# Moving router work from GpSimd to ScalarE and VectorE, and reordering the start, in a two-layer decoder step

## The chip, the core and the metric

The kernel runs on one core of a Trainium2 chip. TensorE (PE), VectorE (DVE), ScalarE (ACT), GpSimd (POOL) and SyncE (SP) each work through a queue of their own; SP and POOL issue the transfers (DMAs). The metric is the device time of one execution in microseconds, the median of several runs.

## The reference, cut to what matters

A step of a two-layer decoder on 256 prompt rows and 8 sample rows (264 in all) of width 1024. Each layer is conditioned by six vectors, computed from `c`; layer 0 has a gated MLP (`a_w_in`, `a_w_s`, `a_w_out`), layer 1 differential attention in its place, and both end with a mixture of 16 experts of which each row takes two.

```python
def ada_mod(c, w, b):
    m = jnp.einsum('bd,de->be', jax.nn.silu(c), w) + b
    return jnp.split(m[:, None, :], 6, axis=-1)
...
for l in range(DEPTH):
    sh1, sc1, g1, sh2, sc2, g2 = ada_mod(c, p['ada_w'][l], p['ada_b'][l])
    h = x * (1 + sc1) + sh1
    out, v_a = chunk_gmlp(h, p['a_w_in'][l], p['a_ln_g'][l], p['a_ln_b'][l],
                          p['a_w_s'][l], p['a_b_s'][l], p['a_w_out'][l])
    x = layer_norm(DEEPNORM_ALPHA * x + (1 + g1) * out, p['ln_g'][l, 0], p['ln_b'][l, 0])
    h = x * (1 + sc2) + sh2
    f = moe(h, p['router_w'], p['router_bias'], p['moe_w_gate'][l], p['moe_w_up'][l], p['moe_w_down'][l])
    x = layer_norm(DEEPNORM_ALPHA * x + (1 + g2) * f, p['ln_g'][l, 1], p['ln_b'][l, 1])
```

## The kernel before, in words

Everything is kept with features on the partitions (`xT`, `hT`, `yT`: 128 x 8 x 264). Weights pass through a ring of six slots of 2 MB (`wring`), loaded by SP in program order; a slot is loaded again when its last reader is done. The order of work on every engine is written by hand, one program for each engine, tied by semaphores.

**Start.** `ada_tile` (L516) multiplies one tile of 512 conditioning columns (all 1024 rows, so pieces of 2 KB in memory) with `cT`: eight matmuls into the four quadrants of one PSUM bank. ACT copies the bank out (`rows`, L1264), `ada_turn` (L448) sums the quadrants and turns them to columns, DVE adds the bias (`mod_rows`, L1604). Tiles 0 to 3 give shift and scale of layer 0, tile 4 half of the gate. Between them PE turns the input rows `x` (L445), then the mixing weights `ws`, which POOL loads at its start (L1197) and masks. DVE then forms `hT` (`modulate`, L1610 to L1616).

**Dense projections** run in three products of rounded halves: high source x high tile, low source x high tile, high source x low tile. ACT rounds (`tile_split`, L1301; `source_split`, L1288), DVE subtracts for the low halves (L1630, L1639), PE multiplies (`project`, L414). The first, `a_w_in`, has four tiles of 96 matmuls; its first group waits for a low source piece before every sixth matmul.

**Router.** `norm_modulated` (L1696, L1698) makes `hT` in four pairs of chunks. For each pair ACT rounds `hhi` (L1358) and POOL subtracts `hlo` (L1231); POOL then applies the affine of the norm, `xT` (L1235). PE computes logits (L589), DVE the selection, a chain of some fifty small instructions (L1830 to L1891), with an Exp on ACT in it. PE counts rows by expert (`small(parts)`, L448), turns `hhi` and `hlo` to rows (L425), which ACT copies out (L1274), and gathers the rows of each expert by a matmul with a selection (L414 with `pick_rounded`). The experts (L658, L670, L688) follow, with 6 MB of weights each.

## Time and profile before

| what | value |
|---|---|
| median of 3 runs | 1177.98 us (1177.28 to 1179.3) |
| profiled execution | 1181.51 us, its span 1179.6 us, mean granted PE clock 0.899 |
| PE busy | 1001.9 us (85%) |
| DVE busy | 500.4 us (42%) |
| ACT busy | 289.8 us (25%) |
| POOL busy | 36.3 us (3%) |
| DMA | 361.67 MB, mean 307 GB/s |
| chain that ended last | PE 59%, DVE 18%, DMA 12%, SP queue 4%, ACT 3%, issue 3% |

A share of busy time is a mean over stages with different limits. The chain that ended last is followed back from the last instruction, at each step to what released it; its rows give a start and a length in microseconds from the start of the span. The timeline rows give, after the instruction, the idle time of the engine before it and what ended it.

### The profile page before, as it was taken

Reading aid. Unit: us, or ns where it says so; the run is one execution under the profiler, and the core shown is the slowest. Engines: PE = TensorE matmul, PEld = TensorE weight load, DVE = VectorE, ACT = ScalarE, POOL = GpSimd, SP = SyncE. Lnnn points to the kernel's source line nnn. Section 1 sums busy time; section 2 is a strip of 40 time slices with the busy share of each in tenths; the row PEclk is TensorE's granted clock in tenths of the full one; section 3 lists DMA queues with packets and bytes.
Section 4 is the critical chain, followed back from the end, with each engine's and each line's share of the span. In section 5 each row is a group of like instructions: output and inputs, shape, how many; then the busy total and the mean of one; then the engine's idle time right before and its main releaser. Section 6 shows DMA issues by size and latency. Waiting matters only on the chain.

```text
span 1179.6 us, 14918 instructions
## 1 busy us (share of the span) xinstructions
PE 1001.9 (85%) x5754; PEld 589.6 (50%) x5754; DVE 500.4 (42%) x910; ACT 289.8 (25%) x495; POOL 36.3 (3%) x53
## 2 busy tenths in 40 slices
PE   2899798999999998799967656588879999999994
PEld 1597584733333344589843334247656333333443
DVE  0433637311111112747759997935374111111125
ACT  1243225311111111453221122134153111111111
POOL 2000003000000000000000000000040000000000
PEclk9699799899999998799977777777888999999997
DMA  9965836199999999752779987984621999999940
GB/s 317 387 249 180 320 144 227 59 414 427 428 429 428 429 428 390 268 214 84 269 277 430 407 332 273 343 298 147 244 109 69 430 428 428 428 428 429 427 207 37
DMA packets 62224, 361.67 MB, mean 307 GB/s; under 512 B 4754, under 2 KB 4947, under 8 KB 45396
## 3 DMA queue, kind: packets, MB, share of 16 engines
q1 hardware_dynamic: 60900, 357.27, 75.8%
q0 software_dynamic: 1264, 3.59, 0.9%
q8 instruction: 38, 0.62, 0.2%
q14 instruction: 22, 0.18, 0.0%
HBM read 357.57 MB, written 3.28 MB: 306 GB/s over the span
## 4 chain that ended last, share of the span: by engine, by line
PE 59%; DVE 18%; DMA 12%; SPq 4%; ACT 3%; issue 3%; DVEq 0%; ACTq 0%
PE gu L658 17%; PE pj L414 15%; PE gu L670 7%; DMA wring<-in_moe_w_up 7%; PE pj L688 4%; DVE reg L2087 4%; DVE wring L2084 4%; DMA wring<-in_ada_w 4%; PE gu L483 4%; PE tb L448 3%; PE pj L516 3%; PE tb L692 2%; SPq L1149 2%; SPq L1147 1%; PE tb L445 1%
## 5 line engine op out<-in xcount | busy, mean ns | idle before, releaser
L658 PE MATMUL gu<-wring,ws 128*64 128x512 f32 x1056 | 235.2, 598 | 3.2 <-DMA wring<-in_moe_w_up 3.2
L1950 DVE TENSOR_TENSOR tokB<-tokB,tb 128x256 f32<-128x256 f32 x33 | 13.9, 421 | 343.1 <-ACT tokB L1398 343.1
L658 PEld LDWEIGHTS gu<-wring,ws 128*64 128x64 f32 x1056 | 76.2, 137 | 158.5 <-issue 153.3
L670 PE MATMUL gu<-wring,tokB 128*64 128x512 f32 x528 | 119.2, 592 | 0.0
L1387 ACT ACTIVATE tokB<-gu 128x512 f32<-128x512 f32 x33 | 35.5, 1075 | 312.1 <-PE gu L658 312.1
L670 PEld LDWEIGHTS gu<-wring,tokB 128*64 128x64 f32 x528 | 39.3, 137 | 74.3 <-issue 74.3
L2084 DVE TENSOR_TENSOR wring<-wring,tokB 128x2048 f32<-128x2048 f32 x32 | 73.1, 2284 | 5.2 <-ACT tokB L1264 3.1
L516 PE MATMUL pj<-wring,cT 128*32 128x512 f32 x384 | 58.9, 741 | 19.1 <-DMA wring<-in_ada_w 19.1
L1264 ACT ACTIVATE reg<-pj 128x264 f32<-128x264 f32 (+1 forms) x85 | 35.8, 422 | 158.7 <-PE pj L414 90.2
L414 PE MATMUL pj<-yT_rounded,wlo 128*128 128x264 f32 x256 | 74.3, 290 | 0.0
L2087 DVE TENSOR_REDUCE reg<-wring 128x32 f32<-128x2048 f32 x32 | 73.1, 2286 | 1.1
L688 PE MATMUL pj<-reg 64*128 64x256 f32 x528 | 65.9, 389 | 4.8 <-ACT reg L1393 1.4
L688 PEld LDWEIGHTS pj<-reg 64*128 64x128 f32 x528 | 48.6, 186 | 18.1 <-ACT reg L1393 13.2
L414 PEld LDWEIGHTS pj<-yT_rounded,wlo 128*128 128x128 f32 x256 | 50.0, 195 | 0.0
L1393 ACT ACTIVATE reg<-gu 128x512 f32<-128x512 f32 x33 | 19.7, 597 | 85.7 <-PE gu L670 85.7
L414 PE MATMUL pj<-tok_rounded,wlo 128*128 128x264 f32 x128 | 37.9, 296 | 0.0
L885 PE MATMUL pj<-wring,reg 128*32 128x512 f32 x256 | 36.4, 693 | 0.6 <-DMA wring<-in_cache_v 0.6
L1630 DVE TENSOR_TENSOR wlo<-wring,half_reg 128x2048 fp32r<-128x2048 f32 x10 | 22.9, 2289 | 29.5 <-ACT half_reg L1301 29.5
L692 PE MATMUL tb<-reg 64*32 64x512 f32 x132 | 34.6, 601 | 0.0
L516 PEld LDWEIGHTS pj<-wring,cT 128*32 128x32 f32 x384 | 11.4, 124 | 43.4 <-issue 27.8
L414 PE MATMUL pj<-hT_rounded,half_reg 128*128 128x264 f32 x96 | 28.8, 299 | 2.2 <-DVE u_rounded L1639 2.2
L863 PE MATMUL gu<-ws,yT 128*128 128x128 f32 x96 | 22.9, 428 | 7.0 <-ACT ws L1487 7.0
(368 smaller groups left out, 1622.5 us busy)
## 6 DMA issues: line engine op xcount, KB each, us to landing
wring<-in_moe_w_gate SPq DMA_DIRECT2D x33, 2048.0 KB, 13.5
wring<-in_moe_w_up SPq DMA_DIRECT2D x33, 2048.0 KB, 17.9
wring<-in_moe_w_down SPq DMA_DIRECT2D x33, 2048.0 KB, 20.0
wring<-in_ada_w SPq DMA_DIRECT2D x24, 2048.0 KB, 13.1
wring<-in_cache_k SPq DMA_DIRECT2D x64, 512.0 KB, 5.6
wring<-in_cache_v SPq DMA_DIRECT2D x64, 512.0 KB, 6.0
wring<-in_a_w_in SPq DMA_DIRECT2D x4, 2048.0 KB, 19.9
wring<-in_a_w_out SPq DMA_DIRECT2D x2, 2048.0 KB, 16.5
```

What stands on the lines that cost most here:

```text
L414: m = pe.matmul(out, lhsT, rhs, start=(j == 0), stop=(j == len(pairs) - 1))
L483: m = pe.matmul(st[which][:, :], kst[:, K_ONE:K_ONE + P], src[:, k, :], start=(k == 0), stop=(k == C - 1))
L516: m = pe.matmul(bank[32 * j:32 * j + 32, 0:512], cT[:, k, :], w[:, k, :], start=(half == 0), stop=(half == 1))
L658: m = pe.matmul(gu[0][SPAN * i:SPAN * (i + 1), :], xe64[:, s // 3, k, :], both[i][:, k, :], start=(k == 0), stop=(k == C - 1))
L670: m = pe.matmul(gu[1][SPAN * h:SPAN * (h + 1), :], aT64[:, k, :], w[:, k, 512 * h:512 * (h + 1)], start=(k == 0), stop=(k == FB - 1))
L688: pe.matmul(pj[2 * h + c // 2][:, TP * (c % 2):TP * (c % 2 + 1)], yrows[rows, c * P:(c + 1) * P], puts[rows, odd, 0:TP], start=(first and ...
L692: m = pe.matmul(sample_bank[32 * h:32 * (h + 1), :], puts[rows, odd, TP:PUT], yrows[rows, :], start=first, stop=last, skip_group_check=True)
L885: m = pe.matmul(pj[2 + n][32 * p:32 * p + 32, :], sW[:, s % 4, 4 * k + p, :], wring[:, slot, p * D + n * 512:p * D + (n + 1) * 512], start ...
L1264: act.activation(dst, bank[0:rows, 0:n] if n < 512 or rows < P or len(dst.shape) == 2 else bank[:, :].rearrange("p (f n) -> p f n", n=dst. ...
L1387: act.activation(atok.rearrange("p (f m) -> p m f", f=FB), gu[0][:, :].rearrange("p (m f) -> p m f", f=FB), ACT.Copy).then_inc(a_ready, 1)
L2084: link(dve.tensor_tensor(keys.rearrange("p (g n) -> p g n", g=2), keys.rearrange("p (g n) -> p g n", g=2), qbc[:, s % 2:s % 2 + 1, :].to_b ...
L2087: i = dve.tensor_reduce(sS[:, s, g0:g0 + 2, :].rearrange("p g x -> p (g x)").unsqueeze(2), keys.rearrange("p (x d) -> p x d", d=HD), AX.X, ...
```

## The change

Four parts. (1) The first four conditioning tiles are loaded as four wide tiles, each 256 rows of all 2048 columns (pieces of 8 KB); `wide_rows` accumulates them into one bank, whose quadrant n holds columns 512n onwards, so that one copy, four plain transposes and four adds follow the last tile. Tile 4 and the turn of `ws` move into and behind the `a_w_in` projections, and POOL's loads wait for the fourth wide tile. (2) The first group of `a_w_in` takes the sixteen products with the high source first and the eight with the low source last; DVE makes the low source after the first low tile, as before, and `ws` copies move behind the tile splits. (3) `hlo` is subtracted by DVE, at three places of the router's chain, and `xT` is made by ACT with Identity, two chunks behind each `hhi`. POOL keeps its two memsets. (4) The counts of earlier experts are added to `pos` by DVE and no longer by three matmuls; only the last two count matmuls wait for the copy of `ncol`.

```diff
-                            if first and h == 0 and f == 0 and j % 6 == 0:
+                            if j < 2 * C and j % 4 == 0:
+                                pe.wait_ge(source_high, sg_.add())
+                            if j >= 2 * C and j % 2 == 0:
                                 pe.wait_ge(source_low, sl.add())
...
+                        if first and h == 0 and f == 0:
+                            group(P, T, [(w[:, k, :], xh[:, k, :]) for k in range(C) for w in (hi, lo)]
+                                  + [(hi[:, k, :], xl[:, k, :]) for k in range(C)], split)
...
-            ada_tile(0, 0, 0)
-            ada_tile(0, 1, 1)
+            def wide_rows(i):
+                loaded(i)
+                w = wring[:, i, :].rearrange("p (j n) -> p j n", j=2)
+                for j in range(2):
+                    for n in range(4):
+                        m = pe.matmul(pj[0][32 * n:32 * n + 32, :], cT[:, 2 * i + j, :], w[:, j, n * 512:(n + 1) * 512],
+                                      start=(i == 0 and j == 0), stop=(i == 3 and j == 1))
...
-            ada_turn(0, 0)
-            for n in range(2, 4):
-                ada_tile(0, n, n)
-                ada_turn(0, n - 1)
-            ada_turn(0, 3)
+            wide_rows(3)
+            pe.wait_ge(pj_evac, g.n)
+            small([((P, P * c, P), tr(mrows[:, c * P:(c + 1) * P])) for c in range(4)])
...
+            for n, s in enumerate((5, 4, 0, 1)):
+                if n == 3:
+                    ada_tile(0, 4, 2)
+                project(s, "a_in", n == 0)
+            at["uv"] = g.n
             pe.wait_ge(ws_masked, 1)
             for q in range(2):
                 small([((P, c * P, P), tr(ws[:, 4 * q + c, :])) for c in range(4)])
-            ada_tile(0, 4, 4)
-            for n, s in enumerate((5, 0, 1, 2)):
-                project(s, "a_in", n == 0)
...
+            first_rows = a["ada_w"][0].rearrange("(i j p) n -> i p j n", i=4, j=2)[:, :, :, 0:4 * 512]
...
+            pool.wait_ge(slot_in[3], 16)
             pool.dma_start(ws[:], a["a_w_s"][0].rearrange("g i j -> i g j")).then_inc(small_in, 16)
...
-                for p in range(4):
-                    two = slice(2 * p, 2 * p + 2)
-                    pool.wait_ge(mod_high, 4 * l + p + 1)
-                    i = pool.tensor_tensor(hlo[:, two, :], hT[:, two, :], hhi[:, two, :].bitcast(F32), ALU.subtract)
-                i.then_inc(hlo_ready, 1)
-                for k in range(C):
-                    i = pool.tensor_scalar(xT[:, k, 0:TP], yT[:, k, 0:TP], vT[:, g0 + k:g0 + k + 1], vT[:, b0 + k:b0 + k + 1],
-                                           ALU.mult, ALU.add)
-                i.then_inc(xt_ready, 1)
...
                     act.activation(hhi[:, 2 * p:2 * p + 2, :], hT[:, 2 * p:2 * p + 2, :], ACT.Copy).then_inc(mod_high, 1)
+                    for k in range(2 * p, 2 * p + 2):
+                        i = act.activation(xT[:, k, 0:TP], yT[:, k, 0:TP], ACT.Identity, bias=vT[:, b0 + k:b0 + k + 1],
+                                           scale=vT[:, g0 + k:g0 + k + 1])
+                i.then_inc(xt_ready, 1)
...
+                def low(p):
+                    two = slice(2 * p, 2 * p + 2)
+                    dve.wait_ge(mod_high, 4 * l + p + 1)
+                    return dve.tensor_tensor(hlo[:, two, :], hT[:, two, :], hhi[:, two, :].bitcast(F32), ALU.subtract)
+                low(0)
+                low(1)
                 empty(dve.tensor_copy(lgT[:], batch()[0:NE, 0:T]))
+                low(2)
...
+                first = nrow[:, NE:2 * NE]
+                dve.tensor_tensor(pos[:, 0:2, :], bank[:, 0:2 * NE].rearrange("p (j e) -> p j e", e=NE),
+                                  first.unsqueeze(1).to_broadcast([P, 2, NE]), ALU.add)
```

The first PE instructions, up to the first projection. Before (`wring` tiles x `cT` are the conditioning columns, `tokB` and `tok` the input rows, `ws` the mixing weights):

```order
L516 MATMUL pj<-wring,cT 32x512 x16
L445 MATMUL tb<-kst,tokB 128x128 x16
L445 MATMUL tb<-kst,tok 128x8 x8
L448 MATMUL tb<-kst,reg 128x9 x4
L516 MATMUL pj<-wring,cT 32x512 x8
L448 MATMUL tb<-kst,reg 128x9 x4
L516 MATMUL pj<-wring,cT 32x512 x8
L448 MATMUL tb<-kst,reg 128x9 x8
L445 MATMUL tb<-kst,ws 128x128 x8
L516 MATMUL pj<-wring,cT 32x512 x8
```

and now:

```order
L547 MATMUL pj<-wring,cT 32x512 x24
L445 MATMUL tb<-kst,tokB 128x128 x16
L445 MATMUL tb<-kst,tok 128x8 x8
L547 MATMUL pj<-wring,cT 32x512 x8
L445 MATMUL tb<-kst,reg 128x128 x4
```

Three tiles now stand ahead of the turn of the input rows, one behind; the sixteen turning matmuls (L448) became four transposes; `ws` and the fifth tile are gone from here.

DVE in the router, from the last pair of `hT` to the Exp (`reg<-hT,mod_high` is the subtraction that makes `hlo`). Before:

```order
L1698 TENSOR_SCALAR hT<-yT,lim 128x256 x2
L1604 SCALAR_TENSOR_TENSOR mT<-tb,adabT 128x36
L1830 COPY rs<-tb 16x264
L1832 COPY lg<-tb 128x32
L1833 COPY lg<-tb 8x16
L1774 TENSOR_REDUCE one<-lg 128x3
L1838 TENSOR_TENSOR lg<-lg,one 128x48
L1774 TENSOR_REDUCE one<-score 128x3
```

and now:

```order
L1718 TENSOR_SCALAR hT<-yT,lim 128x256 x2
L1624 SCALAR_TENSOR_TENSOR mT<-tb,adabT 128x36
L1862 TENSOR_TENSOR reg<-hT,mod_high 128x528 x2
L1866 COPY rs<-tb 16x264
L1862 TENSOR_TENSOR reg<-hT,mod_high 128x528
L1869 COPY lg<-tb 128x32
L1870 COPY lg<-tb 8x16
L1802 TENSOR_REDUCE one<-lg 128x3
L1875 TENSOR_TENSOR lg<-lg,one 128x48
L1862 TENSOR_TENSOR reg<-hT,mod_high 128x528
L1802 TENSOR_REDUCE one<-score 128x3
```

Two subtractions stand ahead of the copy of the logits, one behind it, one between the request for the Exp and the use of its answer.

PE at the count of rows by expert (`key` marks each row's two experts, `ncol` holds the counts). Before:

```order
L448 MATMUL tb<-kst,key 16x1 x3
L448 MATMUL tb<-kst,ncol 128x16
L448 MATMUL tb<-key,kst 128x16
L448 MATMUL tb<-kst,ncol 128x16
L448 MATMUL tb<-key,kst 128x16 x2
L448 MATMUL tb<-kst,ncol 8x16
L448 MATMUL tb<-key,kst 8x16 x3
L448 MATMUL tb<-kst,ncol 128x16 x2
```

and now:

```order
L448 MATMUL tb<-kst,key 16x1 x3
L448 MATMUL tb<-key,kst 128x16 x3
L448 MATMUL tb<-key,kst 8x16 x3
L448 MATMUL tb<-kst,ncol 128x16 x2
```

Three of eleven matmuls are gone, and six of the eight that stay stand ahead of the wait for `ncol`.

## Rows read from the trace of the kernel before

**Rows 1.** The chain that ended last, whole run, in order of time: start us, length us, what.

```profile
17.31 20.97 DMA wring<-in_ada_w
38.32 3.64 PE pj L516 x16
41.97 3.51 PE tb L448 x16
51.40 2.20 DVE wlo L1630
54.36 48.32 PE pj L414 x384
103.47 3.66 PE gu L483 x16
```

**Rows 2.** The same chain, 40 to 60 us, not merged.

```profile
48.04 0.18 DVE hT L1610
```

**Rows 3.** Timeline of the start: start us, us, instruction [idle before <-releaser].

```profile
24.93 1.92 PE L516 MATMUL pj<-wring,cT 128*32 128x512 f32 x16 [1.85 <-DMA wring<-in_ada_w]
...
49.13 1.91 ACT L1301 ACTIVATE half_reg<-wring 128x2048 fp32r<-128x2048 f32 x1 [6.44 <-DMA wring<-in_a_w_in]
...
53.52 2.56 DVE L1639 TENSOR_TENSOR hT_rounded<-hT,yT_rounded 128x528 fp32r<-128x528 f32 x4
```

**Rows 4.** Stretches: busy us of each engine, then PE clock, DMA share, GB/s.

```profile
14.00:38.00 24.00, 14.43 (x88) 6.62 (x88) 3.19 (x7) 1.79 (x3) 1.09 (x1) 0.91 1.05 386
240.00:380.00 140.00, 138.65 (x712) 53.55 (x714) 21.51 (x53) 20.75 (x31) 0.00 (x0) 1.00 1.01 428
206.00:228.00 22.00, 19.62 (x145) 18.80 (x146) 9.52 (x40) 10.43 (x22) 0.00 (x0) 0.84 0.23 87
```

**Rows 5.** Timeline of DVE in layer 0's router.

```profile
187.16 0.74 DVE L1698 TENSOR_SCALAR hT<-yT,lim 128x256 f32<-128x256 f32 x2
...
190.26 2.58 DVE L1698 TENSOR_SCALAR hT<-yT,lim 128x256 f32<-128x256 f32 x2
...
193.60 1.76 DVE L1698 TENSOR_SCALAR hT<-yT,lim 128x256 f32<-128x256 f32 x2
...
201.29 0.50 DVE L1851 TENSOR_TENSOR pair<-pair 128x12 f32<-128x12 f32 x1
...
201.91 0.17 DVE L1853 TENSOR_TENSOR pair<-pair 128x12 f32<-128x12 f32 x1
```

**Rows 6.** Timeline of POOL in the same stretch.

```profile
189.95 2.74 POOL L1231 TENSOR_TENSOR reg<-hT,mod_high 128x528 f32<-128x528 f32 x2 [3.19 <-ACT mod_high L1358]
...
197.40 4.38 POOL L1235 TENSOR_SCALAR xT<-yT,vecT 128x256 f32<-128x256 f32 x8
```

**Rows 7.** Timeline of PE, logits of layer 0.

```profile
190.38 1.96 PE L589 MATMUL tb<-hT,rw 128*16 128x264 f32 x8
...
195.41 1.06 PE L589 MATMUL tb<-hT,rw 128*16 128x264 f32 x4 [1.46 <-DVE hT L1698]
```

**Rows 8.** Timeline of PE, logits of layer 1.

```profile
862.14 2.84 PE L589 MATMUL tb<-hT,rw 128*16 128x264 f32 x12
866.81 1.06 PE L589 MATMUL tb<-hT,rw 128*16 128x264 f32 x4 [1.83 <-DVE hT L1698]
```

**Rows 9.** Timeline of DVE and POOL in layer 1's router.

```profile
860.35 3.06 DVE L1698 TENSOR_SCALAR hT<-yT,lim 128x256 f32<-128x256 f32 x2
...
860.99 0.97 POOL L1226 MEMSET sample_low<- 128x1024 f32 x1
```

**Rows 10.** ACT by line and shape, whole run: count | busy us, mean ns | idle before.

```profile
L1264 ACT ACTIVATE reg<-pj 128x264 f32<-128x264 f32 x72 | 28.1, 391 | 90.2 <-PE pj L414 90.2
...
L1358 ACT ACTIVATE mod_high<-hT 128x528 fp32r<-128x528 f32 x8 | 4.9, 638 | 8.3 <-DVE hT L1698 8.3
```

**Rows 11.** The chain that ended last, end of layer 0's router.

```profile
207.38 3.89 PE tb L448 x22
...
212.35 2.86 ACT tokens_low L1274 x3
```

More of the change, by code:

```diff
@@ L1311, in projected @@
                             tile_split()
-                    if t == 0 and between:
-                        between()
+                    if between and t in between:
+                        between[t]()
             def square(src):
@@ L1334, in _ @@
             act.activation(crow, crow, ACT.Silu).then_inc(c_silu, 1)
-            for n in range(4):
-                rows(0, n)
+            evac(mrows[:, 0:512], n=512)
             tile_split()
@@ L1339, in _ @@
             tile_split()
-            rows(0, 4)
-            projected(abT, ACT.Gelu_apprx_tanh)
+            projected(abT, ACT.Gelu_apprx_tanh, between={2: lambda: rows(0, 4)})
             act.wait_ge(pool_own, 1)
@@ L1440, in _ @@
             answer(lams[0:1, 2:4], lams[0:1, 0:2], ACT.Exp)
-            projected(cqT, ahead=True, scale=HD ** -0.5, between=lambda: rows(1, 4))
+            projected(cqT, ahead=True, scale=HD ** -0.5, between={0: lambda: rows(1, 4)})
             tile_split()
@@ L1732, in _, with low_source @@
             empty(dve.tensor_copy(xT[:, :, TP:T], batch()[:, 0:128].rearrange("p (c r) -> p c r", r=16)[:, :, 0:NB]))
+            bank = batch()[:, :].rearrange("p (c n r) -> p n c r", c=4, n=4)
             for n in range(4):
-                mod_rows(0, n)
-            for q in range(2):
-                empty(dve.tensor_copy(wsT[:, 4 * q:4 * q + 4, :], batch()[:, :].rearrange("p (c t) -> p c t", c=4)))
+                i = dve.scalar_tensor_tensor(mT[:, 4 * n:4 * n + 4, :], bank[:, n, :, 0:NR], float(n // 2),
+                                             adabT[:, 4 * n:4 * n + 4].unsqueeze(2).to_broadcast([P, 4, NR]), ALU.add, ALU.add)
+            empty(i)
             last_empty()
+            def low_source(p):
+                two = slice(2 * p, 2 * p + 2)
+                dve.wait_ge(source_high, sh.add())
+                dve.tensor_tensor(hR[:, two, :], hT[:, two, :], yR[:, two, :].bitcast(F32), ALU.subtract).then_inc(source_low, 1)
             modulate(0, 8, True)
             tile_split()
-            source_split("a_in", hT)
+            for p in range(4):
+                low_source(p)
             tile_split()
@@ L1745, in _ @@
                 tile_split()
+            for q in range(2):
+                empty(dve.tensor_copy(wsT[:, 4 * q:4 * q + 4, :], batch()[:, :].rearrange("p (c t) -> p c t", c=4)))
             mod_rows(0, 4)
```

48 lines of the change are left out of this document (30 added, 18 removed).

## The prediction

> **What bounds the kernel now.** I read the chain of waits first, because it says which engine's time is the kernel's time, and then the timeline at the places that the change touches. The chain at the start [rows 1, 2] runs through four things. First the transfer of the fourth conditioning tile (17.31 to 38.3), then PE's eight matmuls on it (3.64) and the turns behind it (3.51), then `hT` on DVE from 48.04 on and the first low tile at 51.40, and from 54.36 to 102.7 the `a_w_in` projections without a gap. Everything that brings 54.36 forward brings the end forward; everything that is put into the 48.32 of the projections pushes it back. The tile of `a_w_in` that ACT must round first landed at 49.13, when ACT had waited 6.44 for it [rows 3], so the transfers are no more than a step behind. They are the slow party: from 14 to 38 us the DMA engines are full at 386 GB/s with pieces of 2 KB, while in the expert stage pieces of 16 KB run at 428 [rows 4].
>
> In the routers the chain runs through DVE. There the same pair of scalings takes 0.74 in one place and 2.58 or 1.76 in the next, and a 12-element operation 0.50 in place of 0.17 [rows 5]. The long rows lie where POOL is at `hlo` or `xT` (189.95 to 192.7, 197.40 to 201.8), and they end when it ends [rows 6]. In layer 1 a pair even takes 3.06 [rows 9]. So DVE waits for POOL without a semaphore between them, and the chain pays for it.
>
> What a router gains reaches the end. Before the experts the DMA engines are nearly idle (87 GB/s from 206 to 228), afterwards they are full [rows 4]; their end is the first release of a slot plus the bytes, and that release shifts with the router.
>
> **The start.** The four tiles are 8.39 MB. From the two rates I work out a fixed part and a part per byte for each piece, and get 421 GB/s for 8 KB, an estimate: 21.7 becomes 19.9, a gain of 1.8. POOL's loads (1.1 MB) leave this stretch, at 386 GB/s 2.8. The fourth tile thus lands near 33.7, not 38.3. PE is then late by itself: the third wide tile lands at about 28.7, its matmuls take 1.92 at the full clock or 3.64 at the lower one [rows 3, 1], the 24 small transposes of the input rows some 3.5 (sixteen small ones take 3.51 in rows 1), so the fourth begins at 34 to 37 and ends near 37.7. A copy by ACT, four transposes and four adds bring `hT` to begin at about 41 (39.5 to 43), not 48.04.
>
> The first `a_w_in` tile lands 5.4 after the fourth wide tile (2.10 MB at 386), plus up to 2.8 for POOL's loads, which now run beside it: 39 to 42. ACT rounds it in 1.91, so by 43.9. `hT` needs 3.36 (48.04 to 51.40) and ends at 44.4, the low tile takes 2.2, and PE starts at 46.6. The low source (2.56 for four [rows 3]) is no longer ahead of it, since sixteen products with the high source come first. I add 0.3, because POOL's masking of `ws` may now fall beside `hT`: 46.9, that is 7.4 earlier than 54.36.
>
> Against that, two pieces of PE work lose their cover. The fifth tile and the turn of `ws` stood where PE was waiting for `hT`; now they cost 1.92 and about 1.0 (half of the 1.8 that eight of the sixteen in rows 1 take, at the full clock) inside or behind projections that have no gap. The statistics that began at 103.47 wait for them. The start gives 7.4 - 2.9 = **4.5**; with `hT` at 43 and a late masking 2.0, with both early 6.4. SP issues the same transfers; the next tiles have tens of microseconds.
>
> **The routers.** Without POOL the pairs of `hT` come every 1.5 (0.74 and the multiplication ahead of it), the last at about 192.5. Then PE is the limit: sixteen logit instructions from 190.38 at 1.96 for eight end at 194.3, not at 196.5 [rows 7], a gain of 2.2. In layer 1 they start at 862.14 and end at 866.0, not at 867.9 [rows 8]: 1.8.
>
> DVE pays for `hlo` at 0.64 each. Two fit before the logits (192.8 to 194.1). The third fills a wait of 0.4 for transposes and adds 0.25; the fourth stands in the 0.3 in which DVE waits for the Exp and adds 0.35. Together they cost 0.6. The five stretched operations between 199.2 and 201.8 give back 0.3 each, 1.5. At the counts [rows 11], 22 instructions in 3.89 become 16, which is 1.06 less, but DVE adds two sums of 0.2 and a wait; ACT's copies end at 215.21, and DVE's selection as late, so I take 0.8.
>
> ACT takes `xT`: no row shows Identity with a scale and a bias per partition; the nearest is a copy of 264 columns at 0.39, above it one of 528 at 0.64 [rows 10]. Eight of these are 3.1 (at most 5.1). ACT waited 8.3 for DVE in these two places, 4.1 per layer, so I price them at nothing; it ends near 194.6 and the Exp is wanted at 196.3. At the upper value the Exp would be 1 to 2 late.
>
> Layer 0: 2.2 - 0.6 + 1.5 + 0.8 = 3.9. Layer 1: 1.8 - 0.6 + 1.5 + 0.8 = 3.5. Together **7.4**; without the gain at the logits 3.4, with `hlo` wholly hidden and the counts at their full value 9.5.
>
> POOL's two memsets stay. In layer 1 they end at 862.0, beside a scaling that is held until 863.0 [rows 9]. The Trainium skill, SBUF — State Buffer, "Who interferes with whom", has it that any GpSimd instruction locks the shared port against a DVE scaling of this kind, and one that only writes does not lock it against a sum of two SBUF operands. By it a scaling in layer 1 could still wait up to 1.9; as the logits are bound by PE there until 866.0, the sum stays as it is.
>
> The sum is 4.5 + 7.4 = 11.9. The profiled execution took 1181.5 (span 1179.6), 3.5 above the median of the three runs; I take the 11.9 from the median, 1177.98, and get **1166.1**.
>
> **The rivals.**
> 1. The larger pieces are no faster. Then 1.8 goes: 1167.9. For it: the 421 is interpolated. Against it: 428 with pieces of 16 KB [rows 4]. The Trainium skill, DMA: Bandwidth & Descriptors, "Where 436 GB/s comes from", puts the limit of loads from HBM at about 358 GB/s, whatever the piece; by that rule the 386 would already be at the limit and the result 1167.9. The 428 here speaks against it. Chance 0.10.
> 2. PE starts no earlier, since POOL's loads and the `a_w_in` tile meet, or the turns are as long as before. Then only the 2.9 remain: 1178 - 7.4 + 2.9 = 1173.5. For it: ACT already waited 6.44 for that tile. Against it: a whole tile and 1.1 MB are gone from ahead of it. Chance 0.10.
> 3. ACT takes POOL's place: `xT` takes 0.9 each and the Exp of both layers comes some 3 late. Then a router gives 0.8 in place of 3.7: 1172. Against: rows 10. Chance 0.07.
> 4. The change does not do what it says: DVE's long rows are not POOL's doing. Then neither 2.2, 1.8 nor 1.5 come, the routers give 0.4 together, and the time is 1173.1. Against it: long rows begin and end with POOL's. Chance 0.05.
> 5. Slower: the projections stay at PE's lower clock. The same conditioning matmuls take 3.64 or 1.92, a factor of 1.9 [rows 1, 3]; a projection matmul takes 0.126 (48.32 over 384) and would take 0.24. From 105 of the 384 on the gain is gone; with half of them it is 1188. For it: in the start PE is granted the lower clock while it works with short waits. Against it: `a_w_in` follows a wait of PE in the kernel before as well, and got the full clock. Chance 0.05.
>
> **How the numbers follow.** The forecast has 0.63; its own bounds are 1162 to 1173 (5.4 to 15.9 less). A measurement can tell 0.2%, 2.4 us, from no change. Rivals 2 to 4 end 4 to 6 under the old time, and I let a quarter of their 0.22 fall within 0.2%. So 0.90 for faster, 0.05 for the same, 0.05 for slower. The range 1161.5 to 1173.5 takes in the bounds and rivals 1 to 4 nearly whole and leaves out rival 5.
>
> **What would show it.** The first projection matmul at 46 to 48; 1.9 of conditioning matmuls within the projections, and `ws` turned behind them. No DVE scaling over 1 us in layer 0's router, no 12-element row near 0.5, POOL with two memsets alone. The logits' end set by PE's own rate; the Exp waiting for DVE, not DVE for it by more than 0.7. A stall at the Exp, a first projection after 50, or long DVE rows with an idle POOL would show me wrong.

## The result, and the profile after

| | kernel before | changed kernel |
|---|---|---|
| median, first comparison | 1177.63 us (4 runs) | 1159.33 us (4 runs, 1154.28 to 1161.88) |
| ratio, 95% interval | | 0.9837 [0.9806, 0.9869] |
| the same two kernels once more (e5) | 1179.47 us (11 runs) | 1157.86 us (6 runs), 0.9823 [0.9796, 0.9851] |
| profiled execution | 1181.51 us, span 1179.6, PE clock 0.899 | 1159.84 us, span 1158.1, PE clock 0.908 |
| POOL busy | 36.3 us | 17.9 us |

The change is worth 18 to 22 us; the forecast was 11.9, in a range that ended at 1161.5. The direction was right, the size was too small. Where the time went is read from the same chain as in [rows 1]. The chain of waits of the changed kernel, whole run, in order of time (start, length, what):

```profile
6.16 18.40 DMA wring<-in_ada_w
40.70 36.90 PE pj L414 x288
79.46 11.88 PE pj L414 x96
...
93.68 3.66 PE gu L489 x16
...
99.19 3.77 PE gu L489 x16
...
131.53 23.65 PE pj L414 x192
```

The projections begin at 40.70 and not at 54.36: 13.7 earlier, where the forecast had 7.4. They are no longer one block: the fifth conditioning tile stands between 77.6 and 79.46. The statistics behind them (L489, L483 before) begin at 93.53 in place of 103.33 in the timeline (93.68 and 103.47 in the chain), 9.8 earlier (forecast 4.5), so 3.9 of the lead are spent inside (forecast 2.9).

The start itself, in the timeline of PE, ACT and DVE (start, busy us, instruction, and in brackets the idle time before it and what ended it):

```profile
11.83 3.64 PE L547 MATMUL pj<-wring,cT 128*32 128x512 f32 x16 [3.73 <-DMA wring<-in_ada_w]
...
24.60 3.23 PE L547 MATMUL pj<-wring,cT 128*32 128x512 f32 x16 [4.29 <-DMA wring<-in_ada_w]
...
31.23 1.92 PE L547 MATMUL pj<-wring,cT 128*32 128x512 f32 x16
...
35.09 0.17 DVE L1630 TENSOR_TENSOR hT<-xT,mT 128x16 f32<-128x16 f32 x1
...
35.42 1.91 ACT L1318 ACTIVATE half_reg<-wring 128x2048 fp32r<-128x2048 f32 x1 [1.61 <-DMA wring<-in_a_w_in]
...
38.37 2.28 DVE L1650 TENSOR_TENSOR wlo<-wring,half_reg 128x2048 fp32r<-128x2048 f32 x1
...
40.70 0.59 PE L414 MATMUL pj<-yT_rounded,half_reg 128*128 128x264 f32 x1 [6.18 <-DVE wlo L1650]
```

GpSimd's loads are issued from 29.85 on, so the fourth wide tile has landed there; the forecast had 33.7. PE uses it at 31.23, when the input rows are turned. `hT` begins at 35.09 (48.04 in [rows 2]; forecast 41), the first weight tile has landed at 35.42 (49.13 in [rows 3]; forecast 39 to 42). Then DVE alone is the limit: `hT` until 38.37, the low half of the tile until 40.6. PE's wait of 6.18 ends with that low half (`wlo`), no longer with a low source.

The pieces of 8 KB move at the rate that was hoped for. Stretch between the first and the third wide tile (busy us of each engine; then PE clock, DMA share, GB/s):

```profile
11.83:24.60 12.77, 7.28 (x32) 1.25 (x33) 0.00 (x0) 0.00 (x0) 0.00 (x0) 0.97 1.02 414
```

414 here, 386 in [rows 4]. The forecast's estimate was 421. The Trainium skill, DMA: Bandwidth & Descriptors, "Where 436 GB/s comes from", would have held this at about 358 (the first rival); the measurement decides, against that rule. Another page of the Trainium skill, Perfetto Trace Analysis, "Roofline", says that a single active core may draw more than that share, up to about 435 from its 16 engines; the 414 agree.

The router of layer 0, the same places as [rows 5] and [rows 7], and the Exp:

```profile
177.81 0.73 DVE L1718 TENSOR_SCALAR hT<-yT,lim 128x256 f32<-128x256 f32 x2
...
177.93 3.73 PE L611 MATMUL tb<-hT,rw 128*16 128x264 f32 x16
...
181.86 1.08 ACT L1376 ACTIVATE xT<-yT,vecT 128x256 f32<-128x256 f32 x2
...
182.96 1.28 ACT L1296 ACT_TABLE_LOAD   x1
...
183.19 0.21 DVE L1875 TENSOR_TENSOR lg<-lg,one 128x48 f32<-128x48 f32 x1
...
184.26 0.24 ACT L1296 ACTIVATE score<-lg 128x48 f32<-128x48 f32 x1
...
184.53 0.20 DVE L1802 TENSOR_REDUCE one<-score 128x3 f32<-128x48 f32 x1 [0.52 <-ACT score L1296]
```

The long scalings are gone (0.73 where 2.58 and 1.76 stood), the sixteen logit matmuls run without a gap. But ACT's `xT` takes 1.08 for two, not 0.78, and the Exp comes when ACT gets to it, not when DVE is ready: DVE had the input of the Exp ready at 183.4, ACT was free at 184.26, and DVE waits 0.52. Between ACT's last piece, which ends at 182.94, and the Exp stands the load of the Exp's table, 1.28, which the forecast did not name; in the kernel before it ended before the input was ready.

Layer 1, POOL's memsets (the first of two is shown) beside DVE's scaling:

```profile
840.01 0.97 POOL L1253 MEMSET tokens_high<- 128x1024 f32 x1
840.26 2.08 DVE L1718 TENSOR_SCALAR hT<-yT,lim 128x256 f32<-128x256 f32 x2
...
842.05 3.73 PE L611 MATMUL tb<-hT,rw 128*16 128x264 f32 x16
```

The pair next to the two memsets takes 2.08 in place of 0.74. That is the case that the prediction weighed with the Trainium skill, SBUF — State Buffer, "Who interferes with whom": a GpSimd instruction of any kind holds up a DVE scaling. The row agrees with the rule, and the logits are bound by PE all the same (3.73 for sixteen, no gap).

How the lead grows, from the start of the same instruction in both profiled executions:

| up to | before | after | lead |
|---|---|---|---|
| first projection | 54.36 | 40.70 | 13.7 |
| first statistics | 103.33 | 93.53 | 9.8 |
| second statistics, layer 0 | 178.45 | 166.00 | 12.5 |
| first turn of expert activations, layer 0 (`tokB`, L704) | 240.20 | 224.57 | 15.6 |
| query projection | 494.02 | 477.52 | 16.5 |
| second statistics, layer 1 | 847.73 | 827.52 | 20.2 |
| first turn of expert activations, layer 1 | 910.67 | 886.37 | 24.3 |
| end of the span | 1179.6 | 1158.1 | 21.5 |

From the second statistics to the experts the lead grows by 3.2 in layer 0 and 4.1 in layer 1: 7.3, forecast 7.4. The 4.1 is firm: this stretch of layer 1 takes 58.6 to 58.9 in every profile with the router of the change. In layer 0 the same instructions take 56.3 to 59.1 (58.57 here, 61.75 before), so the 3.2 could as well be 2.7 or 5.5. Between the first and the second statistics it grows by 2.7, which the forecast did not have at all (e4). The rest, 3.7 from the query projection to layer 1 and 2.8 lost at the end, lies where there is hardly an edit; e5 shows how far such stretches move by themselves.

### The profile page after: what moved, and what is told of

Same layout as the page of the kernel before. It is cut to its first block, busy times and chain, and to the rows that moved or that the text cites. A ratio compares the mean times of both kernels' runs of the same rounds, so it can differ in the third digit from the quotient of the medians.

```text
span 1158.1 us, 14827 instructions
## 1 busy us (share of the span) xinstructions
PE 987.4 (85%) x5714; PEld 574.3 (50%) x5714; DVE 496.1 (43%) x918; ACT 295.3 (25%) x508; POOL 17.9 (2%) x29
## 3 DMA queue, kind: packets, MB, share of 16 engines
q0 software_dynamic: 1264, 3.59, 0.9%
## 4 chain that ended last, share of the span: by engine, by line
PE 63%; DVE 16%; DMA 10%; ACT 4%; SPq 3%; issue 3%; DVEq 0%; ACTq 0%
PE gu L684 19%; PE pj L414 15%; PE gu L696 8%; DMA wring<-in_moe_w_up 6%; PE pj L714 4%; DVE reg L2127 4%; DVE wring L2124 4%; PE gu L489 3%; PE pj L522 3%; DMA wring<-in_ada_w 3%; PE tb L448 3%; PE tb L718 2%; SPq L1176 2%; ACT reg L1413 1%; SPq L1174 1%
## 5 line engine op out<-in xcount | busy, mean ns | idle before, releaser
L522 PE MATMUL pj<-wring,cT 128*32 128x512 f32 x320 | 46.4, 705 | 8.9 <-DMA wring<-in_ada_w 8.6
L414 PE MATMUL pj<-pick_rounded,tokens_high 128*128 128x264 f32 x96 | 26.7, 312 | 4.3 <-ACT tokens_low L1291 4.3
L414 PE MATMUL pj<-hT_rounded,half_tokB 128*128 128x264 f32 x96 | 27.3, 284 | 0.0
L704 PEld LDWEIGHTS tb<-kst,tokB 128*128 128x128 f32 x132 | 13.8, 141 | 27.0 <-issue 25.1
```

The costliest lines, as they stand in the source:

```text
L414: m = pe.matmul(out, lhsT, rhs, start=(j == 0), stop=(j == len(pairs) - 1))
L522: m = pe.matmul(bank[32 * j:32 * j + 32, 0:512], cT[:, k, :], w[:, k, :], start=(half == 0), stop=(half == 1))
```

## The experiments

The theory after the result: (a) GpSimd's early loads cost the start far more than their bytes; (b) the order "high source first" is taken by all five dense projections, not only by the first, and gives 2 to 3 us in all; (c) the routers gained as forecast, and ACT's `xT` gives some of it back. Rivals stand with each run. Each is the changed kernel with one edit, e14 is the kernel before with one edit. A kernel's median has an interval of about 0.3% (3.5 us), so steps of 1 or 2 us are read in the stretches of the profile. The last two columns are starts on PE, in us of the profiled run; they are 11.83 and 40.70 in the changed kernel, 19.44 and 54.36 in the kernel before.

| run | median us | ratio to before, interval | first tile used | first projection |
|---|---|---|---|---|
| e1 all loads of GpSimd early | 1164.11 | 0.9872 [0.9850, 0.9895] | 18.14 | 47.80 |
| e2 `ws` and `bsb` early | 1164.42 | 0.9886 [0.9860, 0.9912] | 17.94 | 47.15 |
| e3 narrow tiles | 1161.19 | 0.9856 [0.9833, 0.9880] | 12.28 | 45.04 |
| e4 order of splits as before | 1162.23 | 0.9850 [0.9826, 0.9874] | 12.04 | 42.31 |
| e5 changed kernel again | 1157.86 | 0.9823 [0.9796, 0.9851] | 11.89 | 41.70 |
| e6 input rows earlier | 1158.22 | 0.9822 [0.9799, 0.9846] | 11.81 | 40.66 |
| e7 two `xT` pieces later | 1154.75 | 0.9782 [0.9752, 0.9812] | 12.07 | 41.60 |
| e8 e6 and e7 | 1152.56 | 0.9767 [0.9742, 0.9792] | 12.12 | 40.66 |
| e9 `ws` early | 1162.35 (one run) | | 15.00 | 44.63 |
| e10 `bsb` early | 1155.35 (one run) | | 14.12 | 43.77 |
| e11 narrow tiles, loads later | 1159.20 | 0.9835 [0.9794, 0.9876] | 12.19 | 45.93 |
| e12 router as before | 1161.27 | 0.9853 [0.9819, 0.9887] | 11.82 | 41.02 |
| e13 `ws`, `bsb` on SyncE's queue | 1160.37 | 0.9835 [0.9796, 0.9874] | 15.20 | 45.01 |
| e14 before, loads wait | 1181.09 | 1.0013 [0.9991, 1.0034] | 12.06 | 55.89 |

### GpSimd's loads: e1, e2, e9, e10, e13

```diff
 e1:
-            pool.wait_ge(slot_in[3], 16)
 e2 (in e9 only the first load stands ahead of the wait, in e10 only the second):
-            pool.wait_ge(slot_in[3], 16)
             pool.dma_start(ws[:], ...)
             pool.dma_start(bsb[:], ...)
+            pool.wait_ge(slot_in[3], 16)
 e13:
+            sp.dma_start(ws[:], ...).then_inc(big_in, 16)
+            sp.dma_start(bsb[:], ...).then_inc(big_in, 16)
             first_rows = a["ada_w"][0]...
```

> Edit: the changed kernel without GpSimd's wait for the fourth wide tile, so that its small loads start with the span as they did before. Theory (what the forecast priced at 2.8 us by bytes is in truth held up by the thousands of very small pieces of these loads): the first row transposes go back from 6.1 to about 11 us, the first conditioning tile is used at 17 to 19 instead of 11.8, the first projection starts at 46 to 48 instead of 40.7, and the whole is 5 to 7 us above the changed kernel, near 1165. Rival (only their 1.1 MB count): the first projection starts at 43 to 44, the whole is 2 to 3 us above the changed kernel, near 1162.

> Edit: the changed kernel with the two large loads of GpSimd (ws and bsb, the most bytes, pieces of 512 bytes) issued ahead of its wait, while those with pieces of 4 to 64 bytes (ws00, router weights, biases) stay behind it. If the number of very small pieces is what held up the start, this costs no more than the bytes do: first projection at 42.5 to 43.5, first row transposes at 6 to 8. If the bytes of ws and bsb, or their own queue, are what held it up, the first projection starts at 45 to 48 as in the run with every load early.

> Edit: the changed kernel with the load of ws alone (512 KB in 1024 pieces of 512 bytes) ahead of GpSimd's wait for the fourth wide tile. With ws and bsb ahead of it the first wide tile was used at 17.9 and the first projection came at 47.2, against 11.8 and 40.7. If it is the small pieces that cost, ws has nearly all of it: first wide tile at 16.5 to 18, first projection at 45.5 to 47. If the bytes cost, each load has half: 14.5 to 15.5, projection at 43 to 45. If it is the 128-fold reading of one 4 KB row by bsb: 12 to 13, projection at 41 to 42.5.

> Edit: the same with the load of bsb alone (512 KB in 128 pieces of 4 KB, all read from the same row) ahead of the wait. If small pieces cost: first wide tile at 12 to 13.5, first projection at 41 to 43. If bytes: 14.5 to 15.5 and 43 to 45. If the one row read 128 times: 16.5 to 18 and 45.5 to 47.

> Edit: the changed kernel with ws and bsb loaded by SyncE's queue, ahead of the first wide tile, and only the tiny loads left to GpSimd behind its wait. If 1.05 MB cost their bytes (2.5 us at the stream's 421 GB/s), the first wide tile is used at 14 to 15 and the first projection starts at 43 to 44.5, against 17.9 and 47.2 from GpSimd's queue. If they cost the same 6 us on any queue: 17 to 18.5 and 46.5 to 48.

e1 bears theory (a) out: the first tile is 6.3 late, the first projection 7.1 (6.1 against e5), the median 5 to 6. The rows that SyncE had issued ahead of every tile come late as well: PE turns them at 12.34, in the changed kernel at 6.09. e2 then takes the reason away that I had for it: the thousands of tiny pieces (`ws00`, router weights) are not needed, `ws` and `bsb` alone make the first tile 6.1 late and the projection 6.45. e9 and e10 say that neither is special: 512 KB in pieces of 512 bytes delay the first tile by 3.2, 512 KB in pieces of 4 KB by 2.3 (14.12, just under the reading by bytes). So it goes mostly by bytes, as the second of their three readings had it, with one reserve: until the first tile is used, the trace counts the load of either run on GpSimd's queue as 128 packets of 4 KB, so that the two differ less than was meant. And the price is two and a half times that of the bytes: 1.05 MB are 2.5 us at 421 GB/s, and the first tile is 6.1 late. e13 finds the other factor, the queue: 15.20 and 45.01, just past the ends of what the bytes were to ask. There SyncE also issues the first tile 1.1 later (5.26 in place of 4.16, behind the two loads), while in e2 it issues it at 4.16 as in the changed kernel; so what is late in e2 is the transfer, not its issue. Stretch from the start to the first use of the first wide tile, e13 (columns as above):

```profile
0.00:15.20 15.20, 1.55 (x10) 1.25 (x11) 1.18 (x7) 2.34 (x2) 0.85 (x5) 1.00 0.79 281
```

and e2, with PE's first turn of rows and first use of the tile:

```profile
13.04 0.53 PE L445 MATMUL tb<-kst,tok 81*128 81x81 f32 x2 [13.04 <-DMA tok<-in_ada_b]
...
17.94 3.22 PE L547 MATMUL pj<-wring,cT 128*32 128x512 f32 x16 [2.88 <-DMA wring<-in_ada_w]
...
0.00:17.94 17.94, 1.55 (x11) 1.25 (x12) 1.19 (x7) 2.34 (x2) 2.35 (x7) 1.00 0.87 324
```

In the changed kernel 11.83 us at 271 GB/s make 3.21 MB until the first tile is used. In e13 15.20 at 281 make 4.27 MB: just 1.06 more, the two loads and nothing else, and 3.4 us. In e2 17.94 at 324 make 5.81 MB: 2.6 more, although the loads are the same. While the first tile still lacked its last pieces, 1.5 MB more of the tiles behind it had been moved than in the changed kernel. The 48 KB of `ada_b`, issued ahead of every tile, are first used at 13.04 in e2 and at 6.39 in e13. I infer from these bytes and times that loads on a second queue hold up some pieces of a transfer while others work ahead on what nobody waits for yet, and a transfer counts only when its last piece has landed. Which of the 16 DMA engines were late, the profile (their mean) does not show. The Trainium skill, DMA: Bandwidth & Descriptors, "Queues, rings and completion order", has each engine alternate between the queues that have work for it; the 1.5 MB agree with that, but do not prove it.

### Is it the wait alone? e14

```diff
 kernel before:
+            pool.wait_ge(slot_in[3], 16)
             pool.dma_start(ws[:], a["a_w_s"][0].rearrange("g i j -> i g j")).then_inc(small_in, 16)
```

> Edit: the kernel before with one line of the change alone: GpSimd's loads wait for the fourth conditioning tile. Theory: the row transposes begin at 6 to 6.5 instead of 11.1, the first conditioning tile is used at 12 to 12.5 instead of 19.4, and the first projection starts at 47 to 49 instead of 54.4 (its weight tile, and its turn of ws, which now waits for the late load, are next): 5 to 7 us faster than before. Rival: ws is turned on PE ahead of the fifth conditioning tile there, so its late arrival (mask done at 44 to 46) holds PE and the gain is 2 us or less.

The rival won, and by more than it asked. The first tile is used 7.4 earlier (12.06), as the theory has it, and the first projection 1.5 later. PE, ACT and DVE in the timeline of e14:

```profile
46.83 1.97 PE L445 MATMUL tb<-kst,ws 128*128 128x128 f32 x8 [7.12 <-POOL ws L1214]
...
47.93 1.91 ACT L1302 ACTIVATE half_reg<-wring 128x2048 fp32r<-128x2048 f32 x1 [11.01 <-DMA wring<-in_a_w_in]
...
49.56 0.18 DVE L1611 TENSOR_TENSOR hT<-xT,mT 128x16 f32<-128x16 f32 x1
```

PE waits 7.12 for POOL's mask of `ws`, whose load now comes late, and DVE's copies of the turned `ws` stand ahead of `hT` (49.56, before 48.04). The first weight tile, too, landed only at 47.93, behind the fifth conditioning tile. From such a landing to the projection e3 takes 4.3 (40.75 to 45.04), so without the wait for `ws` the projection could hardly have come before 52, 2 earlier than in the kernel before (an estimate from these rows). So the wait on GpSimd brings its 7 us only together with the rest of part 1 of the change, which moves `ws` and the fifth tile behind the first projection. The wait alone gives nothing; the moves without the wait were not tried in the kernel before.

### The wide tiles: e3, e11

```diff
 e3 and e11 (the narrow loads, `rows` and `mod_rows` follow suit):
-            wide_rows(0)
-            wide_rows(1)
-            wide_rows(2)
+            ada_tile(0, 0, 0)
+            ada_tile(0, 1, 1)
...
-            wide_rows(3)
+            ada_turn(0, 0)
+            for n in range(2, 4):
+                ada_tile(0, n, n)
+                ada_turn(0, n - 1)
+            ada_turn(0, 3)
 e11 besides:
-            pool.wait_ge(slot_in[3], 16)
+            pool.wait_ge(slot_in[5], 16)
```

> Edit: the changed kernel with the first 2048 conditioning columns read again as four tiles of 512 columns with the turns between them; the loads of GpSimd still wait for the fourth tile. Theory: of the 13.7 us that the first projection came earlier about 6 to 7 belong to GpSimd's loads, about 1 to the order of the split products, and the rest, 5 to 6, to the wide tiles (larger pieces 2, the three turns, now one, 3 to 4). First projection at 45.5 to 47, the whole 5 us above the changed kernel. Rival: the wide tiles are worth nearly all of it: first projection at 51 or later. Other rival: they are worth only the 1.8 us of the larger pieces: first projection at 42 to 43.

> Edit: the changed kernel with the four narrow conditioning tiles and the turns of before, and GpSimd's loads held until the first weight tile has landed, instead of the fourth conditioning tile. Theory: with narrow tiles the first projection came 4.3 us later (45.0), not by the turns (hT was done at 38.9, against 38.4) but because the first weight tile landed at 40.7 instead of 35.4, with GpSimd's loads in its way; held back, it lands near 37 and the first projection comes at 41 to 42. Rival: the pieces of 2 KB alone make the weight tile late: it lands at 40 or later and the projection stays at 44 to 45.

e3 fell just under the lower end (45.04), but my account of it was wrong: the turns cost nothing there. e3, DVE and ACT:

```profile
35.59 0.17 DVE L1630 TENSOR_TENSOR hT<-xT,mT 128x16 f32<-128x16 f32 x1
...
40.75 1.91 ACT L1317 ACTIVATE half_reg<-wring 128x2048 fp32r<-128x2048 f32 x1 [6.60 <-DMA wring<-in_a_w_in]
```

`hT` begins at 35.59, 0.5 later than with wide tiles; the first weight tile lands at 40.75 in place of 35.42. e11 was to free the weight tile, and did (37.97, where the theory had 37); and yet the projection came at 45.93. e11, PE, ACT and DVE:

```profile
32.57 3.64 PE L522 MATMUL pj<-wring,cT 128*32 128x512 f32 x16 [2.30 <-DMA wring<-in_ada_w]
36.14 3.59 PE L448 MATMUL tb<-kst,reg 128*128 128x9 f32 x16
...
37.97 1.91 ACT L1317 ACTIVATE half_reg<-wring 128x2048 fp32r<-128x2048 f32 x1 [1.03 <-DMA wring<-in_a_w_in]
...
39.99 0.17 DVE L1630 TENSOR_TENSOR hT<-xT,mT 128x16 f32<-128x16 f32 x1
```

Here the fourth tile found PE at its lower clock (3.64 and 3.59, where e3 had 1.92 and 1.95), and with narrow tiles sixteen turns stand between it and `hT`: 39.99. So neither reading of e11 gave its number. What the width is worth is 3.3 to 5.2 us, by whichever of two things is late: the weight tile (37.97 behind the 2 KB pieces alone, 40.75 with GpSimd's loads beside it as well), or the turns at a low clock. In the changed kernel neither is. The medians show 0 to 3 us of it: how much of the start's lead stays to the end is within the intervals.

### The order of the split products: e4

```diff
-                            if j < 2 * C and j % 4 == 0:
-                                pe.wait_ge(source_high, sg_.add())
-                            if j >= 2 * C and j % 2 == 0:
+                            if first and h == 0 and f == 0 and j % 6 == 0:
...
-                        if first and h == 0 and f == 0:
-                            group(P, T, [(w[:, k, :], xh[:, k, :]) for k in range(C) for w in (hi, lo)]
-                                  + [(hi[:, k, :], xl[:, k, :]) for k in range(C)], split)
-                        else:
-                            group(P, T, [(w[:, k, :], x[:, k, :]) for k in range(C) for w, x in ((hi, xh), (hi, xl), (lo, xh))])
+                        group(P, T, [(w[:, k, :], x[:, k, :]) for k in range(C) for w, x in ((hi, xh), (hi, xl), (lo, xh))], split)
```

> Edit: the changed kernel with the old order of the split products in the first group of all five dense projections (high by high, high by low, low by high for each chunk). Theory: each first group waits for its low source again. First attention-input projection: start later by about 1 us. Output projection: 0.7 us later after its conditioning tile. Query projection 0.7, second output projection 0.3, key and value projection nothing: in all 2 to 3 us above the changed kernel. Rival, as the forecast had it: only the first projection gains and the rest of the lead has another source: 0 to 1 us.

Theory (b) holds, a little above its numbers: the median is 2.9 to 4.4 above the changed kernel, with intervals that overlap, so the proof lies in the stretches: `a_w_in` 0.7 (PE's wait is 6.90 in place of 6.18), `a_w_out` 2.2, the query projection 0.7 (16.12 from the statistics to its start, 15.40 in the changed kernel), the second output projection 0.3 (a wait of 2.38 in place of 2.05), key and value nothing: 3.2 of it outside the first. The 2.2 are more than the wait. Output projection, PE's first matmul, and a stretch 2 to 4 us behind it (columns as above), e4:

```profile
133.98 0.36 PE L414 MATMUL pj<-hT_rounded,half_reg 128*128 128x264 f32 x1 [2.15 <-DVE u_rounded L1653]
...
136.00:138.00 2.00, 2.00 (x11) 0.50 1.05 408
```

and the changed kernel:

```profile
131.53 0.36 PE L414 MATMUL pj<-hT_rounded,half_reg 128*128 128x264 f32 x1 [1.41 <-ACT hT_rounded L1305]
...
133.00:135.00 2.00, 2.00 (x19) 1.00 1.04 401
```

The wait is 2.15 for the low source and 1.41 for the high one, 0.74 apart. Behind the longer wait the granted clock falls to 0.50 for some 4 us, as it does in the kernel before and in e14; behind the shorter it stays at 1.00. The other 1.46 go with it (28.56 from the start of this projection to the next statistics, 27.10 in the changed kernel, and 27.1 in every other run with the new order).

### The routers: e12, e7

e12 undoes the exchange, e7 splits ACT's `xT`:

```diff
 e12, POOL (DVE's `low` calls and ACT's Identity pieces go):
+                    i = pool.tensor_tensor(hlo[:, two, :], hT[:, two, :], hhi[:, two, :].bitcast(F32), ALU.subtract)
+                i.then_inc(hlo_ready, 1)
...
+                    i = pool.tensor_scalar(xT[:, k, 0:TP], yT[:, k, 0:TP], vT[:, g0 + k:g0 + k + 1], vT[:, b0 + k:b0 + k + 1],
+                                           ALU.mult, ALU.add)
 e7, ACT (DVE waits for these two ahead of its scaling of `xT`):
-                    for k in range(2 * p, 2 * p + 2):
+                    for k in range(2 * p, 2 * p + 2) if p < 3 else ():
                         i = act.activation(xT[:, k, 0:TP], yT[:, k, 0:TP], ACT.Identity, bias=..., scale=...)
...
+                for k in (6, 7):
+                    i = act.activation(xT[:, k, 0:TP], yT[:, k, 0:TP], ACT.Identity, bias=..., scale=...)
+                i.then_inc(xt_ready, 1)
                 for half in range(2):
                     for c in range(C):
                         evac(xg[:, c, half * T:(half + 1) * T])
```

> Edit: the changed kernel with the router's work as before: low halves and affine result back on GpSimd, none of it on VectorE or ScalarE. Theory, as forecast: from the logits to the count of picks each layer takes 16.6 to 17.0 us instead of 14.7, from the count to the experts' first activations 2 to 3 us more in layer 1; in all 7 to 9 us slower than the changed kernel, near 1166. Rival (ScalarE in GpSimd's place costs as much as GpSimd did): within 2 us of the changed kernel.

> Edit: the changed kernel with the last two of ScalarE's eight affine pieces of each layer (chunks 6 and 7) moved behind its low copies, where nothing waits for them until the scaling ahead of the experts. Theory: ScalarE's pieces (0.49 us each, forecast at nothing) keep the router's exponential late by 0.5 to 0.8 us per layer; it then comes earlier by that, and the count of picks by 0.5 to 0.8 us per layer: 1.0 to 1.5 us lower in all. Rival: in layer 0 the conditioning tile on PE holds the key's transposes anyway, so that only layer 1 gains: 0.5 to 0.8 us.

e12, the router of layer 0, POOL and DVE:

```profile
178.03 2.74 POOL L1259 TENSOR_TENSOR reg<-hT,mod_high 128x528 f32<-128x528 f32 x2 [3.19 <-ACT mod_high L1385]
178.35 2.58 DVE L1725 TENSOR_SCALAR hT<-yT,lim 128x256 f32<-128x256 f32 x2
...
185.49 4.38 POOL L1263 TENSOR_SCALAR xT<-yT,vecT 128x256 f32<-128x256 f32 x8
...
188.85 0.50 DVE L1891 TENSOR_TENSOR pair<-pair 128x12 f32<-128x12 f32 x1
```

The long rows of [rows 5] and [rows 6] are back to the hundredth. From the logits to the count of picks (the first matmul with `ncol`) e12 takes 18.3 and 18.0, more than the 17 expected, since the count now stands behind the key's matmuls; behind the count nothing is lost (29.4 in layer 1), where 2 to 3 were expected. From the second statistics to the first turn of expert activations 61.84 and 61.40, against 58.57 and 58.85 in the changed kernel: 5.8 of the routers' 7.3 come from this exchange, the rest from the counts. The shorter stretch from the logits to the first matmul of the count (`key`), which the clock disturbs less, says the same: 16.32 and 15.93 in e12, 16.31 and 15.94 before, 13.30 in both layers of e5, together 5.7. So 7 to 9 was too much for the exchange itself; against the profiles with the shortest layer 0 (56.3) it would be 8. The medians differ by only 2 to 3.5: the intervals are as wide as that, and from the query projection to layer 1's second statistics, where it has no edit, the profiled run of e12 was 3.2 and 5.5 shorter than the two profiles of the changed kernel.

In e7 the Exp waits for DVE again, and the median is 3.1 below e5, more than the 1.5 of the theory, though the two intervals overlap. Layer 1:

```profile
849.33 0.24 ACT L1296 ACTIVATE score<-lg 128x48 f32<-128x48 f32 x1 [0.17 <-DVE lg L1880]
...
864.00:866.00 2.00, 2.00 (x18) 1.00 0.00 0
```

From the logits to the count it takes 14.1 in both layers in place of 14.7 (e5; 15.7 in layer 0 of the first profile), the 0.5 to 0.8 that the theory gave. In layer 1 another 2.6 come behind it, from the count to the first turn of expert activations (27.0 in e7 and in e8; 29.5 to 29.7 in both profiles of the changed kernel and in its nine other variants with this router). The changed kernel in the same stretch:

```profile
864.00:866.00 2.00, 2.00 (x11) 0.50 0.00 0
```

Its clock is at 0.50 (1.2 of 2.4 GHz) while the rows are picked, from 857 to 867; in e7 it falls after 858 and is back at 862. So the larger part of what e7 gains in layer 1 is the clock. What decided it the rows do not tell: PE's wait ahead of the key's matmuls is no shorter in e7 (1.78, against 1.59).

### The input rows earlier, and both: e6, e8

```diff
             wide_rows(1)
-            wide_rows(2)
             pe.wait_ge(x_in, 32)
...
+            wide_rows(2)
             wide_rows(3)
```

> Edit: the changed kernel with the turn of the input rows moved on PE ahead of the third wide tile, so that the fourth wide tile is used when it lands (29.8) and not 1.4 us later. Theory: hT begins at 33.7 instead of 35.1, the low half of the first weight tile at 37.3 (then bound by ScalarE's high half, 35.4 and 1.9), first projection at 39.6, 1.1 us earlier; whole 1 us lower. Rival: the first projection is bound by the arrival of the first weight tile and stays at 40.7.

> Edit: the last two edits together. Theory: the gains add, 2.0 to 2.6 us below the changed kernel. Rival: one hides the other or the clock gives it back: within 1 us of it.

e6 missed: the first projection stays at 40.66. The fourth tile in e6:

```profile
29.77 3.32 PE L547 MATMUL pj<-wring,cT 128*32 128x512 f32 x16 [2.26 <-DMA wring<-in_ada_w]
```

It is used 1.46 earlier and takes 1.40 longer: PE now stood idle for 2.26 ahead of it, and runs it at the lower clock; the turn follows at 33.82, in the changed kernel at 33.87. The 40.66 is the rival's number, but not for its reason: the weight tile had landed by 35.62, and DVE's low half still waited for `hT` until 38.33. Against e5, whose start had the lower clock, e6 is 1.0 earlier, but its median is no lower. e8 is 5.3 below e5, more than the 2.6 of the theory, clear of both intervals, and 2.2 below e7, which is within them: that the two gains add is not shown. e8 is the fastest version here: 1152.56, ratio to the kernel before 0.9767 [0.9742, 0.9792].

### The same kernel again: e5

> The changed kernel itself, once more. It shows how far stages that no edit touches move between two runs of one program. Theory: the first projection starts at 40.7 within 0.3 us, the routers' stretches from the logits to the count of picks stay within 0.1 us where TensorE's granted clock is the same, and stretches of PE work after a wait (statistics to output projection, query to attention) differ by up to 3.5 us with the clock. Rival: they are the same within 0.3 us, so that the differences of 3 us seen in these stretches belong to the edits.

e5, PE in the start:

```profile
24.63 3.64 PE L547 MATMUL pj<-wring,cT 128*32 128x512 f32 x16 [4.33 <-DMA wring<-in_ada_w]
28.20 3.41 PE L445 MATMUL tb<-kst,tokB 128*128 128x128 f32 x16
```

The third wide tile ends 0.4 later than in the changed kernel's first profile and the turns run at the lower clock, so that the first projection comes at 41.70, not within the 0.3 that I gave it. From the first statistics to the output projection it takes 34.81, in the first profile 38.00, with the same instructions (34.7 to 38.2 over the runs with the changed order); the stretch from the query rows to the attention takes 48.1 here and 53.8 in the first profile. So the first theory holds in kind, with more than its 3.5, and what the table of leads gains in the attention and loses at the end cannot be put down to the change. The first statistics begin at 95.40 here, so that the start's lead of 9.8 is 7.9 in this profile.

## Why the prediction missed

- **What bounds the start.** Right for the chain, which ran through the tile, its turn, `hT` and the low half. That all of its lead reaches the end is shown only for large steps: e1 and e2, 6.5 to 7.1 later at the first projection, end 5 to 6.5 later; for e3, e11 and e13, 4 to 5 later there, the medians are 0 to 3 above, within the intervals.
- **The price of GpSimd's loads** (2.8, their bytes at 386 GB/s) is the step that failed: e1 and e2 give 6.1 to 6.3 at the first tile. On SyncE's queue it would have been nearly right (e13: 3.4); on a queue of their own they cost twice that, and 1.5 MB more of later tiles move meanwhile. Had 6.2 stood in the place of 2.8, the start would have come to 7.9.
- **The fourth tile and what follows it** were put at 33.7 and 41, came at 29.85 and 35.09, 3.9 and 5.9 earlier. The 3.9 are the same term; the larger pieces, 414 GB/s against the estimate's 421, were right in size. PE was late by itself, as forecast, but by 1.4; its end near 37.7 allowed 2.1 (the forecast's own terms give 34.1 to 35.8 for the start, not 34 to 37). From the end of that tile to `hT` it took 1.9 (33.15 to 35.09), where the forecast left 3.3. The 0.3 for the masking was not needed: it runs from 43.78 on.
- **The first weight tile**, 39 to 42 with up to 2.8 for GpSimd's loads beside it, landed at 35.4. They hardly held it up in this order; with narrow tiles they did (40.75 in e3, 37.97 in e11).
- **The added PE work** was taken at 2.9 and measured 3.9: the fifth tile 1.9 as priced, the turn of `ws` 1.5 with DVE's copy waited for (0.44), and the rest mostly lower clock at the beginning (the first 24 matmuls take 4.65, before 4.41).
- **The order of the products** was priced at the first projection alone. The edit is in the helper that all five dense projections call; it gave 3.2 more (e4), of which 1.5 is clock. This is the second step that failed: the forecast put these four places at nothing, without a reason.
- **The routers**, 7.4 forecast, 7.3 measured. That they agree to 0.1 is luck: layer 1 gave 4.1 for 3.5, and layer 0, by its clock, 2.7 to 5.5 for 3.9. Inside, ACT's `xT` at nothing was wrong (0.49 each and not 0.39, a table load of 1.28 behind it, the Exp 0.6 late, e7); the logits gave 2.4 and 2.0 for 2.2 and 1.8. The upper bound of 9.5 is 9.1 by its own terms.
- **The rivals.** The first (pieces no faster) fell by 414 GB/s. The second is refuted by 40.70. The third, ACT in POOL's place, is there in kind with a fifth of its size (0.6 a layer, not 3). The fourth fell with e12. The fifth, the projections at the lower clock, shows in the first sixteen matmuls only (0.42 each, the clock at 0.50 from 40 to 44). Its counterargument was misread: before, the first thirteen had 0.42 as well, so the difference is the 0.24 above.

With the measured start and PE work and with e4 the sum reads: start 13.7 - 3.9 = 9.8, order elsewhere 3.2, routers 7.3, together 20.3, between the 18.3 and the 21.6 of the two comparisons; with e5's start it is 18.4. It is put together after the fact, from stretches that move by 2 us and more between profiles, so its closeness proves little.

What stays open: which DMA engines the second queue held up, why the clock falls behind one wait of about two microseconds and not behind another (the runs show only that at the output projection it fell in all three profiles with the old order and in none with the new), and how much of the 18 to 22 us is movement of the clock in stretches without an edit.

## What to carry to other kernels

Price a transfer that runs beside a stream by what is late with it, not by its bytes: a tile is there when its last piece is, and on a second queue the loads here cost over twice their bytes (6.1 us for 2.5). Before a gain is booked for an edit to a helper, list its callers; before it is booked for an added wait, list what else stands on the awaited data (e14: the first tile 7 us earlier, nothing at the end). And where PE waits for a few microseconds, look at the clock behind the wait too: here steps of 0.6 or 0.7 were followed by 1.5 to 2.6 of higher clock (e4, e7), and a tile that was used earlier (e6) lost to the clock all that it had won.

## What was not expected of the hardware

- 1.05 MB in two loads delay the first tile by 6.1 us on GpSimd's queue and by 3.4 on SyncE's, ahead of the same stream.
- The same output projection ran into a granted clock of 0.50 behind a wait of 2.15 us, and kept 1.00 behind one of 1.41 (1.46 us of difference).
- ACT's Identity with a scale and a bias per partition takes 0.59 for 128 x 256 (0.49 from one to the next), where its plain copy of 128 x 264 takes 0.39.
